# Projections of the second block moved between its heads, layer norms of two fused passes, and a new order in the head loop

### What is the reference?

```python
def _hybrid_mixer(h, ...):
    proj = h @ w_in + b_in
    z, xbc, dt_raw, q, k, v, f_raw = _split_cols(proj, IN_SIZES)
    xbc = silu(_causal_dwconv(xbc, conv_w, conv_b))
    xs, bm, cm = _split_cols(xbc, (512, 256, 256))
    y = _ssd_scan(xs, softplus(dt_raw), -exp(a_log), bm, cm, d_skip)      # per head: decays exp(A_t - A_s), causal
    y = y * silu(z)                                                       # z is the gate: needed only here
    y_ssd = grouped_rmsnorm(y) * ssd_norm_g
    F = cumsum(log_sigmoid(f_raw))
    y_att = softmax(q @ k.T * d ** -0.5 + F[t] - F[s], causal) @ v        # 8 heads of 64
    return concat([y_ssd, y_att]) @ w_out

h = _layer_norm(ALPHA * h + mix, ln1_g, ln1_b)      # (u - mu) * rsqrt(var + eps) * g + b
ffn = _hier_moe(h, ...)                             # logits h @ [rg_w, re_w]: 4 + 16 columns
h = _layer_norm(ALPHA * h + ffn, ln2_g, ln2_b)
```

### What does the change do?

Of the 24 units of the second block only 16 stay ahead of the head loop: `xbc`, the first halves of q and k, and v. The second half of q is projected in head 0, that of k in head 1, and the four units of z one each in heads 1, 3, 5 and 7, between the turning of the attention weights and their products with v. In heads 3, 5 and 7 the product of the head before also moves to that place. The scores of the first group come behind the first half of head 0, and all broadcasts `Ab` share bank 4. z is loaded last of the weights of w_in, into q's slot. z's bias and its silu move to the end of the loop.

The layer norms take the row sums from the residual additions themselves (`accum_out`), do the centring and the gain in one pass and the scaling and the bias in another, and interleave the two tiles. ScalarE's table of roots is loaded once ahead of the last expert rows. The router multiplies with its 20 columns as the stationary side, for all 256 tokens at once, and transposes the result.

Of the lines below the list shows the core; the rest are names and two buffers.

```diff
--- before.py
+++ after.py
@@ the plan of the banks
-    for name in ("q", "k", "z", "v"):
-        for n in range(2):
-            job((name, n))
+    for key in (("q", 0), ("k", 0), ("v", 0), ("v", 1)):
+        job(key)
...
-    scores(GROUPS2[0], (5, 6, 7))
     for h in range(SH):
-        job(("Ab", h), (2, 3, 4))
+        job(("Ab", h), (4,))
+        if h < 2:
+            job(("qk"[h], 1), (2 + h,))
+        if h == 0:
+            scores(GROUPS2[0], (5, 6, 7))
...
+            if h == 1:
+                for tt in range(TT):
+                    job(("z", tt), (2 + tt,))
...
+Z_UNIT_AT = (1, 3, 5, 7)
+SPLIT_AT = {0: 2, 1: 2, 2: 1}
@@ the order of the weights in the ring: v before z
+          (("v",), cols(m, (V2, 512)), ("v", 1)),
           (("z",), cols(m, (Z2, 512)), ("z", 1)),
-          (("v",), cols(m, (V2, 512)), ("v", 1)),
@@ TensorE
-            for name, jobs in (("xbc", 4), ("q", 2), ("k", 2)):
+            for name, jobs in (("xbc", 4), ("q", 1), ("k", 1)):
                 for n in range(jobs):
                     split_channel_rows((name, n))
-            for name in ("z", "v"):
-                split_rows([(name, tt) for tt in range(TT)])
+            split_rows([("v", tt) for tt in range(TT)])
...
-            for name in ("q", "k", "v"):
-                wait_drained(pe, (name, 1))
+            for key in (("q", 0), ("k", 0), ("v", 1)):
+                wait_drained(pe, key)
             pe.wait_ge(cum_ready.sem, 2)
-            scores2(GROUPS2[0])
             for h in range(SH):
                 ps = claim(("Ab", h))
                 fill(pe.matmul(ps[:, 0:T], ident[0:16, h:h + 1].broadcast_to([16, P]), dtf[0:16, 5, :],
                                start=True, stop=True), ("Ab", h))
-                if h:
+                if h < 2:
+                    split_channel_rows(("qk"[h], 1))
+                if h == 0:
+                    scores2(GROUPS2[0])
+                elif h < 3 or h % 2 == 0:
                     y_head(h - 1)
+                if h == 3:
+                    for name in "qk":
+                        wait_drained(pe, (name, 1))
                 if h % 2:
                     n = h // 2
                     if n + 1 < len(GROUPS2):
                         scores2(GROUPS2[n + 1])
+                    turn_probs(GROUPS2[n])
+                    if h >= 3:
+                        y_head(h - 1)
+                    q = Z_UNIT_AT.index(h)
+                    split_rows([("z", tt) for tt in range(TT)], range(q, q + 1))
                     outputs2(GROUPS2[n])
             y_head(SH - 1)
...
-                ps = claim(("route", tt))
-                fill(product(ps[:, 0:20], lambda k: hT[:, k, tt * P:(tt + 1) * P], lambda k: wr[:, k, :]), ("route", tt))
+            ps = claim(("route",))
+            fill(product(ps[0:20, 0:T], lambda k: wr[:, k, :], lambda k: hT[:, k, :]), ("route",))
+            wait_drained(pe, ("route",))
+            transposes(("routeT",), [route_T[0:20, tt * P:(tt + 1) * P] for tt in range(TT)], width=20, rows=20)
@@ VectorE, in the head loop
+                if h == 0:
+                    mask2(GROUPS2[0])
+                split_weights(SPLIT_AT.get(h, 0))
+                if h == SH - 1:
+                    for tt in range(TT):
+                        ps = wait_filled(dve, ("z", tt))
+                        drains(V.tensor_tensor(z2[:, tt, :], ps[:, :], brow[:, 0:512], ALU.add), ("z", tt))
@@ VectorE, both layer norms
+            def layer_norm(residual, loaded, done, out_):
+                before = ln_mu.n
+                def sums(tt):
+                    for hf in range(2):
+                        residual(tt, hf)
+                    mu = coef2[:, 0, tt:tt + 1]
+                    step(V.tensor_tensor(mu, row_sum[:, 0, tt:tt + 1], row_sum[:, 1, tt:tt + 1], ALU.add))
+                    step_on(ln_mu, V.tensor_scalar(mu, mu, -1.0 / D, None, ALU.mult))
+                def centred(tt):
+                    dve.wait_ge(vec_loaded, loaded)
+                    step(V.scalar_tensor_tensor(hn[:, tt, :], out_[:, tt, :], coef2[:, 0, tt:tt + 1], vec[:, 0, :], ALU.add, ALU.mult))
+                def inverted(tt):
+                    dve.wait_ge(ln_sq.sem, before + tt + 1)
+                    invert_mean_squares(D, 1e-5, coef2[:, 1, tt:tt + 1], coef2[:, 2, tt:tt + 1], ln_inv)
+                def finished(tt):
+                    dve.wait_ge(ln_rstd.sem, before + tt + 1)
+                    done.fire(V.scalar_tensor_tensor(out_[:, tt, :], hn[:, tt, :], coef2[:, 3, tt:tt + 1], vec[:, 1, :], ALU.mult, ALU.add))
+                sums(0)
+                centred(0)
+                sums(1)
+                inverted(0)
+                centred(1)
+                finished(0)
+                inverted(1)
+                finished(1)
...
+                drain_step(V.scalar_tensor_tensor(r, r, ALPHA, ps[:, :], ALU.mult, ALU.add, accum_out=row_sum[:, hf, tt:tt + 1]),
+                           ("wo", tt, hf))
@@ ScalarE, in the head loop
                 dec_e.fire(run(seg[:, h % 2, :], seg[:, h % 2, :], ACT.Exp))
+                split_weights(SPLIT_AT.get(h, 0))
+                if h < 2:
+                    (take_q, take_k)[h](1)
+                if h == 0:
+                    exps(GROUPS2[0])
...
+            for tt in range(TT):
+                wait_drained(act, ("z", tt))
+                z_ready.fire(run(z2[:, tt, :], z2[:, tt, :], ACT.Silu))
@@ ScalarE, ahead of the last expert rows
+            step(run(warm, C("rank")[:, 0:1], ACT.Sqrt))
             take_outputs(LAST)
```

More of the change, by code:

```diff
@@ L237, in psum_plan @@
             job(("h1T", tt, hf))
-    for tt in range(TT):
-        job(("route", tt))
+    job(("route",))
+    job(("routeT",))
     job(("rank",))
@@ L368, in build @@
         hT = shaped(hT_f, KT, T)
+        squares = shaped(hT_f, TT, D)
         sm = shaped(hT_f, 2, NH, T)
         ex = shaped(ex_f, 2, NH, T)
[L372 removed]
+        small = Region(sb("small_vectors", 806), 806)
         stat = small.take(4, TT)
@@ L396, in build @@
         coef2 = small.take(4, TT)
+        row_sum, warm = small.take(2, TT), small.take(1)
         pw = sb("pool_w_blocks", LAYERS, 2, P)
@@ L719, in split_channel_rows, with split_rows @@
                     ins.then_inc(units_free, 1)
-            def split_rows(keys):
-                ps = [claim(key) for key in keys]
-                for q in range(ROW_UNITS):
+            def split_rows(keys, part=range(ROW_UNITS)):
+                ps = [bank(key) if part[0] else claim(key) for key in keys]
+                for q in part:
                     u = by_units[keys[0]] - ROW_UNITS + q
@@ L1393, in _ @@
                     conv2.fire(ins) if k == 3 else step(ins)
-                split_weights(1)
-            split_weights(ROW_UNITS)
+                if n < 6:
+                    split_weights(1)
+            split_weights(UNITS)
             dve.wait_ge(brow_loaded, 32)
-            for tt in range(TT):
-                ps = wait_filled(dve, ("z", tt))
-                drains(V.tensor_tensor(z2[:, tt, :], ps[:, :], brow[:, 0:512], ALU.add), ("z", tt))
-            split_weights(1)
             for tt in range(TT):
@@ L1450, in _ @@
                 copy_T(("mT", tt, 0), tt, 0, g8, mixT)
-            def layer_norm(tt, residual, loaded, done, x):
-                for hf in range(2):
-                    residual(hf)
-                s = coef2[:, :, tt:tt + 1]
-                step(V.tensor_reduce(s[:, 0, :], x[:, tt, :], AX_X, ALU.add))
-                step_on(ln_mu, V.tensor_scalar(s[:, 0, :], s[:, 0, :], -1.0 / D, None, ALU.mult))
-                dve.wait_ge(ln_sq.sem, ln_mu.n)
-                invert_mean_squares(D, 1e-5, s[:, 1, :], s[:, 2, :], ln_inv)
-                dve.wait_ge(ln_rstd.sem, ln_mu.n)
-                step(V.tensor_scalar(x[:, tt, :], x[:, tt, :], s[:, 0, :], s[:, 3, :], ALU.add, ALU.mult))
-                dve.wait_ge(vec_loaded, loaded)
-                step(V.tensor_tensor(x[:, tt, :], x[:, tt, :], vec[:, 0, :], ALU.mult))
-                done.fire(V.tensor_tensor(x[:, tt, :], x[:, tt, :], vec[:, 1, :], ALU.add))
@@ L1467, in residual1 @@
-            def residual1(tt):
-                def one(hf):
-                    r = x[:, tt, hf * 512:(hf + 1) * 512]
-                    ps = wait_filled(dve, ("wo", tt, hf))
-                    drain_step(V.scalar_tensor_tensor(r, r, ALPHA, ps[:, :], ALU.mult, ALU.add), ("wo", tt, hf))
-                return one
-            for tt in range(TT):
-                layer_norm(tt, residual1(tt), 16 * 3, h1_ready, x)
+            def layer_norm(residual, loaded, done, out_):
[23 more added lines that the diff above has]
+                finished(1)
@@ L1632, in _, with residual2 @@
             take_outputs(LAST)
-            def residual2(tt):
-                def one(hf):
-                    r = x[:, tt, hf * 512:(hf + 1) * 512]
-                    ps = wait_filled(dve, ("acc", tt, hf))
```

(17 more changed lines are left out.)

40 lines of the change are left out of this document (22 added, 18 removed).

### What does the profiler show before the change?

One profiled execution on the slowest core, in us unless ns is written; L12 is line 12 of the kernel. 1 busy time (PEld: TensorE's weight loads), 2 busy tenths in 40 slices (PEclk: granted clock), 3 DMA queues, 4 the chain that ended last, 5 costly groups with the idle time before them and its releaser, 6 DMA issues.

```text
span 959.9 us, 11281 instructions
## 1 busy us (share of the span) xinstructions
PE 858.2 (89%) x4398; PEld 685.4 (71%) x4398; DVE 566.9 (59%) x863; ACT 452.8 (47%) x714; POOL 66.0 (7%) x112
## 2 busy tenths in 40 slices
PE   5999979799997869988998689999989999999991
PEld 4777967577796659976753678888867767777770
DVE  2364753345574367642224674454557988888885
ACT  2236652224664353542211144443456776777762
POOL 1123030112203000011100000000000000000000
PEclk9999979799997988995569589999999999999995
DMA  9554161244523324520010372545538988988941
GB/s 308 149 185 175 36 149 66 86 130 160 176 89 109 114 84 137 208 93 1 0 45 0 114 281 88 186 183 199 199 144 309 358 334 311 366 330 326 353 171 44
DMA packets 54933, 163.07 MB, mean 170 GB/s; under 512 B 10081, under 2 KB 22625, under 8 KB 50785
## 3 DMA queue, kind: packets, MB, share of 16 engines
q1 hardware_dynamic: 45264, 156.09, 45.2%
q10 hardware_dynamic: 9456, 5.74, 2.8%
q0 software_dynamic: 160, 0.52, 0.2%
HBM read 161.30 MB, written 1.05 MB: 169 GB/s over the span
## 4 chain that ended last, share of the span: by engine, by line
PE 83%; DVE 9%; ACT 5%; issue 2%; DMA 1%; POOL 0%; ACTq 0%; DVEq 0%; POOLq 0%
PE bank L693 15%; PE bank L1056 12%; PE bank L1058 11%; PE bank L1057 11%; PE bank L716 4%; PE bank L718 4%; PE bank L717 4%; PE bank L732 3%; PE bank L997 3%; PE bank L733 2%; PE bank L734 2%; PE bank L749 2%; PE bank L1037 2%; PE bank L788 1%; DVE unit_low L1174 1%
## 5 line engine op out<-in xcount | busy, mean ns | idle before, releaser
L1174 DVE TENSOR_TENSOR unit_low<-weight_ring,unit_high 128x1024 fp32r<-128x1024 f32 x256 | 312.1, 1232 | 147.5 <-ACT unit_high L1652 144.5
L1652 ACT ACTIVATE unit_high<-weight_ring 128x1024 fp32r<-128x1024 f32 x256 | 269.1, 1063 | 178.6 <-PE bank L1058 123.5
L1056 PE MATMUL bank<-unit_high,sorted_high 128*128 128x512 f32 x320 | 130.1, 407 | 5.3 <-DVE unit_low L1174 5.3
L1057 PE MATMUL bank<-unit_low,sorted_high 128*128 128x512 f32 x320 | 127.7, 399 | 0.0
L1058 PE MATMUL bank<-unit_high,sorted_low 128*128 128x512 f32 x320 | 127.5, 398 | 0.0
L693 PE MATMUL bank<-weight_ring,normed_T 128*128 128x296 f32 (+4 forms) x320 | 98.4, 468 | 1.1 <-DVE normed_T L1170 1.1
L716 PE MATMUL bank<-tokens_high,unit_high 128*128 128x256 f32 x320 | 93.0, 291 | 6.0 <-DVE unit_low L1174 6.0
L718 PE MATMUL bank<-tokens_high,unit_low 128*128 128x256 f32 x320 | 90.7, 283 | 0.0
L717 PE MATMUL bank<-tokens_low,unit_high 128*128 128x256 f32 x320 | 90.7, 283 | 0.0
L693 PEld LDWEIGHTS bank<-weight_ring,normed_T 128*128 128x128 f32 x320 | 62.7, 198 | 32.4 <-issue 17.7
L1056 PEld LDWEIGHTS bank<-unit_high,sorted_high 128*128 128x128 f32 x320 | 60.8, 190 | 24.9 <-issue 5.5
(11 more groups left out here) (253 smaller groups left out, 1164.4 us busy)
## 6 DMA issues: line engine op xcount, KB each, us to landing
weight_ring<-in_w_gate SPq DMA_DIRECT2D x16, 2048.0 KB, 7.8
weight_ring<-in_w_up SPq DMA_DIRECT2D x16, 2048.0 KB, 8.1
weight_ring<-in_w_down SPq DMA_DIRECT2D x16, 2048.0 KB, 8.0
weight_ring<-in_w_in SPq DMA_DIRECT2D x12, 2048.0 KB, 8.3
weight_ring<-in_w_out SPq DMA_DIRECT2D x6, 2048.0 KB, 7.9
weight_ring<-in_w_in SPq DMA_DIRECT2D x4, 1536.0 KB, 10.0
weight_ring<-in_w_in SPq DMA_DIRECT2D x4, 1024.0 KB, 7.3
weight_ring<-in_w_in SPq DMA_DIRECT2D x2, 1184.0 KB, 8.1
```

What stands on the lines that cost most here:

```text
L1056: pe.matmul(dst[:, :], t_hi, w_hi, start=first, stop=False)
L1057: pe.matmul(dst[:, :], t_hi, w_lo, start=False, stop=False)
L1174: return V.tensor_tensor(out_, whole, high.bitcast(F32), ALU.subtract)
L1652: return nc.scalar.activation(out_, in_, func, **kw)
```

### How long did it take before?

| what | value |
|---|---|
| median of three runs | 957.36 us (956.32 to 959.05) |
| the profiled execution's own time | 961.68 us |
| its span, from the first to the last instruction | 959.9 us |
| TensorE busy | 858.2 us, 89% |
| VectorE busy | 566.9 us, 59% |
| ScalarE busy | 452.8 us, 47% |
| mean granted TensorE clock | 0.912 of full |

### What happened to the run time?

Faster: a run takes 3.5% less time than it did.

The changed kernel took 924.0 us in the median of four runs (922.42 to 927.57), the kernel before 958.2 beside it; the ratio is 0.965, with an interval of 0.9617 to 0.9684. Timed a second time it took 927.3 against 957.91, ratio 0.9662 (0.9635 to 0.9688). The forecast was 933.0: the direction and the range held, but the gain, 31 to 34 us, is larger than the 24.5 of the sum.

A forecast was written before the change was run, and what follows sets the result against it. TensorE was taken to bound the kernel, on the wait chain for most of the span. Stretch and loop -11.8, out projection -2.5, layer norms -2.5 and -6.7, router -1: -24.5, giving 937.2, by the median 933 us; range 916 to 947.

The forecast's parts named there:

- Stretch, -22.8: Split projections ahead of the second block's head loop: eight units of 2.85 us leave, so it ends 22.8 us earlier.
- Ahead of the loop, +1.5: Gap between last projection unit and head loop: about 5.2 us instead of 3.7, waiting for v's takings and masked products.
- The wait ahead of the first z unit, 2.9: First head: z's late DMA holds ScalarE, so TensorE waits 2.9 us for k's bank to be emptied.
- The loop, +9.5: Second block's head loop: 69.7 us against 60.2, with eight units added and a quarter of small work at half clock.
- Out projection, -2.5: Behind the head loop: starts at full clock in most executions, saving 2.9 us at most, taken as 2.5.
- First layer norm, -2.5: From the last out product to the second tile's transposes: 6.3 us instead of 8.85, taken as 2.5 us less.
- Router, -1: Router: 16 wide passes plus copy, transposes and add replace 32 passes; between -2.0 and +1.3 us, taken as -1.
- Last layer norm, -6.7: Kernel's end: 10.4 us instead of 17.1, so 6.7 less; only 2.6 less if accumulator reads cost 1.22.
- The profile's own 4.3 us: Whole kernel: the profiled execution before lay 4.3 us above the median, so that was taken off the forecast time.
- A: Head loop at full clock throughout: loop 56.3 us, total 918 by the median; chance 0.17.
- B: Head loop at half clock throughout, moved units included: loop 101.8 us, total 970 by the median; chance 0.08.
- C: Head loop: ScalarE, VectorE and shared-bank waits add two microseconds at each of four pairs; 943 by the median; chance 0.15.

The follow-up runs named there:

- the second profile: The changed kernel run and profiled once more with no edit, to see how its loop differs between executions; its loop took 65.1 us.
- the combined version: Changed kernel with z loaded early, four unread matmuls behind the out projection and the y banks claimed in head 1: 913.2 us, ratio 0.9523.
- the early load: Changed kernel with v loaded and projected ahead of q and k, so z's transfer ends before the loop: 922.9 us, ratio 0.9632.
- the unread matmuls: Changed kernel with four matmuls nobody reads in TensorE's wait behind the out projection: 924.1 us, ratio 0.9634; also used in two later kernels.

### Why the prediction came out as it did

- **Stretch, -22.8.** Measured -22.6, and -23.1 in the second profile.
- **Ahead of the loop, +1.5.** +1.8. The wait is the one named, for the masked products; the combined version takes it away by the later claim.
- **The wait ahead of the first z unit, 2.9.** 2.74, by the chain that was worked out: the second q unit ends near 408.4, the weights land 8.5 later, and ScalarE's work behind them takes 6.3 (6.96 said). All waits of the loop together are 4.4 us in the first profile and 3.1 in the second, 4.9 said.
- **The loop, +9.5: this term was mis-sized.** It is +1.7 in the first profile and +4.9 in the second and three others. Its parts as forecast, in the first profile, and in the second: small work 35.2, 30.4, 35.1; q and k 12.9, 12.8, 11.2; z 16.7, 14.2, 15.7; waits 4.9, 4.4, 3.1. The pattern (the clock falls about once in a pair of heads and the z unit brings it back) is what the second profile shows in three of the four pairs. What was too large is the wait ahead of q, behind which the clock did not fall in the second profile, the share of the z units at half clock, and the waits; the first profile also has no fall in its last two pairs.
- **Out projection, -2.5.** In the five profiles with this loop, two began it at full clock (29.2 us, -3.0) and three did not (32.2 to 32.3). "In most executions" was too much.
- **First layer norm, -2.5.** 6.3 us said, 5.8 measured and a handover. The read that the trace of before did not show on VectorE costs 0.08, below the 0.2 taken.
- **Router, -1: wrong in its working.** Between -1.4 and +1.1 from the second tile's transposes to the ranks, by the clock. The working set the old router at half clock against the new one near full; at the same clock the new one is some 0.8 us longer (the estimate above), and it waits 0.99 us more for both tiles' copies, which was left out. Where the stage is shorter, it is by the clock and not by the new shape.
- **Last layer norm, -6.7.** -7.4; two residuals with their reads take 1.4 us and not 1.8. The early table load is a small part: before, VectorE waited 1.09 us for the first tile's root and 0.27 for the second's.
- **The profile's own 4.3 us.** Right to take off, for the most part: the start of the stretch before, 361.9, lies 3.4 us behind the median of the 14 profiles, 358.5, in code ahead of every edit.
- **Rivals.** The times lie about midway between the forecast and A (full clock in the whole loop, 918), but no profile of the changed kernel has A's loop; the early load comes near it with 0.94. B (half clock in the whole loop) did not occur with the z units in it. C did not occur: no pair waits two microseconds more.

The row of 16 transposes before, alone at 0.50 with 0.99 behind them, has a second beside it now. In the second profile 16 transposes run alone (505.13, 3.68 us, 0.55 granted) and the router behind them at 1.00 (509.80, 3.61 us). In the first the same 16 (3.78 us, 0.50) are followed by a router partly at half (5.96 us, 0.60). Of the nine profiles that have these 16 transposes without the unread matmuls ahead of them, six have the clock back at 1.00 when the router begins, three do not. So the clock came back behind transposes alone, but not in every execution. As to waits: in the first profile the clock fell at those of 2.74 and 1.41 us (0.73 from 422.00 to 424.00, 0.79 from 432.00 to 434.00, 0.50 for the next two us of each). The falls near 433 and 447 in the second profile (0.87 from 432.00 to 434.00, 0.78 from 446.00 to 448.00), each within score products and with no gap of 0.7 us near, show that a gap is not needed. In the loop without units the clock fell at the wait of 1.23 us and then stayed at half for 49 us (0.50 from 426.00 to 475.19), of which TensorE was idle for 0.84.

What stays open: why the same loop falls in its third pair in four executions and not in one, and what each of the three edits of the combined version is worth alone.

### What carries over to other kernels?

A stretch in which TensorE is busy can still run at half speed (the loop before: busy for 49.8 of 55.8 us, at 0.50); read the granted clock of each stretch, and the length of a known group of matmuls, beside its idle time. Dense work that is due soon anyway paid most inside such a stretch here, and its operands should be there before: a late load, with ScalarE working in order behind it, cost TensorE a wait of 2.7 us and half a unit at half clock. And time an edit of a few microseconds by its stage, not by the total: unchanged code differed by 6.6 us between executions.

### What did the runs show that was not expected?

- Adding some 16 us of unread matmuls made the loop 4 us shorter (0.54 to 0.93 granted); theory K had it 7.6 shorter.
- The same instructions took 1.99 us in one execution (1.00 granted) and 3.77 in another (0.50), with no wait near them.
- A row sum taken with the residual costs VectorE 0.08 us behind a pass of 0.69.
